# Branch X: queries stacked as high and low parts, doubled keys, and seven gate slots before its attention

### Which function is being tuned?

```python
def memory_cross_attention(zq, mem, mem_g, w_mem_kv, q_g, k_g):
    B, S, _ = zq.shape
    q = rms_norm(zq.reshape(B, S, X_HEADS, X_HEAD_DIM), q_g)
    kv = rms_norm(mem, mem_g) @ w_mem_kv
    k = rms_norm(kv[..., :X_Q].reshape(B, N_MEM, X_HEADS, X_HEAD_DIM), k_g)
    v = kv[..., X_Q:].reshape(B, N_MEM, X_HEADS, X_HEAD_DIM)
    s = jnp.einsum('bqhd,bkhd->bhqk', q, k, preferred_element_type=jnp.float32) * (X_HEAD_DIM ** -0.5)
    p = jax.nn.softmax(s, axis=-1).astype(v.dtype)
    return jnp.einsum('bhqk,bkhd->bqhd', p, v).reshape(B, S, X_Q)
...
        merged = (gates[:, :, 0] * (oa @ wb[BR_A:BR_B])
                  + gates[:, :, 1] * (ob @ wb[BR_B:BR_C])
                  + gates[:, :, 2] * (oc @ wb[BR_C:BR_X])
                  + gates[:, :, 3] * (ox @ wb[BR_X:]))
        x = x + merged @ w_out[l]
```

### Which lines change?

GpSimd writes the normalized keys of all four heads twice, side by side (`KX`), between the two halves of branch C. Eight groups are transposed on TensorE instead of six: four of queries, as before, and four of doubled keys, one for each head. ScalarE copies the high parts and VectorE subtracts to get the low parts: a query's high part on 64 rows and its low part on the other 64, a key's high and low parts as two tiles of 128 rows. A unit's scores are then two single-pass products. Seven slots of the first gate stand between the groups of transposes, so that this gate is cut into 20 slots instead of 13. The split of the last quarter of branch A's output is done one unit later. New tiles lie over others that are no longer used; their places and the longer signals are left out below.

```diff
     "C": Branch("C", 2, 4, HD, 96, 32, 8, 54, 6),
-    "X": Branch("X", 1, 4, HD, 144, 48, 12, 66, 6),
+    "X": Branch("X", 1, 4, HD, 144, 48, 12, 66, 8),
 }
 B_CPREP0 = 12
+X_PARTS = (("K", 0), ("K", 1), ("Q", 0, 0), ("Q", 0, 1), ("Q", 1, 0), ("Q", 1, 1), ("K", 2), ("K", 3))
...
 PER = {"A": 12, "B": 12, "C": 8, "X": 12}
-FRONT = {"A": 5, "B": 0, "C": 5, "X": 0}
+FRONT = {"A": 5, "B": 0, "C": 5, "X": 7}
 FIRST = {"A": 1, "B": 1, "C": 2, "X": 1}
...
         VLX = take("VLX", [P, MT, 4, 2 * HD], F32R)
+        XK0 = take("XK0", [P, 2, MT * P], F32R)
+        take("before_XK1", [P, NTOK])
+        XK1 = take("XK1", [P, 3, 2, MT * P], F32R)
+        take = arena()
+        take("before_XQ0", [P, 2, NT, 256])
+        XQ0 = take("XQ0", [P, 2, NTOK], F32R)
+        take("before_XQ3", [P, NTOK])
+        XQ3 = take("XQ3", [P, NTOK], F32R)
+        take = arena()
+        take("before_KX", [P, 4, NT, 256])
+        KX = take("KX", [P, MT, 4, 2 * HD])
         take = arena()
...
+        xq = (XQ0[:, 0, :], XQ0[:, 1, :], XQ2[:], XQ3[:])
+        def xk(h, lo):
+            return XK0[:, lo, :] if h == 0 else XK1[:, h - 1, lo, :]
         def v_raw(br, it):
...
                         norm_p(l, BR[name], it)
+                        if name == "C" and it == 0:
+                            for t in range(MT):
+                                ins = pool.tensor_copy(KX[:, t, :, :].rearrange("p h (c d) -> p h c d", c=2),
+                                                       mkv[:, t, 0:4 * HD].rearrange("p (h d) -> p h d", h=4)
+                                                       .unsqueeze(2).to_broadcast([P, 4, 2, HD]))
+                            ins.then_inc(x_twice.sem, 1)
                 norm_p(l, BR["X"], 0)
...
                     act.activation(hi[:, i, :], raw[:, i, :], ACT.Copy).then_inc(mw_hi.sem, 1)
-                if u in (14, 16, 18, 20):
+                if u in (14, 16, 18, 21):
                     o_high(l, 0, (u - 14) // 2)
...
                 br = BR["X"]
-                prep_copies(l, br.prep0, [(QT[:, j, c:c + n], P, n) for j in range(2) for c, n in ((0, 512), (512, 256))]
-                            + [(KT[:, j, 0:512], P, 512) for j in range(2)])
+                act.wait_ge(o_out.sem, o_out.at(l, 10))
+                act.sem_inc(passed["act"], 1)
+                for i, (kind, n, *half) in enumerate(X_PARTS):
+                    b = prep_banks[i % 3]
+                    act.wait_ge(prep_t.sem, prep_t.at(l, br.prep0 + i + int(X_PARTS[i] == ("Q", 1, 0))))
+                    if kind == "K":
+                        act.activation(xk(n, 0), b[:], ACT.Copy).then_inc(prep_ev.sem, 1)
+                        continue
+                    c, w = ((0, 512), (512, 256))[half[0]]
+                    act.activation(xq[2 * n][0:HD, c:c + w], b[0:HD, 0:w], ACT.Copy)
+                    act.activation(xq[2 * n + 1][HD:P, c:c + w], b[HD:P, 0:w], ACT.Copy).then_inc(prep_ev.sem, 1)
                 attend(l, br, 0, [(1, 13, fg_mm, 4 * 13 + 3, 14)])
...
                     dve.tensor_tensor(lo[:, i, :], raw[:, i, :], hi[:, i, :], ALU.subtract).then_inc(mw_lo.sem, 1)
-                if u in (15, 17, 19, 21):
+                if u in (15, 17, 19, 22):
                     o_low(l, 0, (u - 15) // 2)
...
                     attend(l, BR["C"], it, [((m + 20) % 2, 7 + m) for m in range(3 * it + 1, 3 * it + 4)])
+                for i, (kind, n, *half) in enumerate(X_PARTS):
+                    b = prep_banks[i % 3]
+                    dve.wait_ge(prep_ev.sem, prep_ev.at(l, BR["X"].prep0 + i))
+                    if kind == "K":
+                        dve.tensor_tensor(xk(n, 1), b[:], xk(n, 0), ALU.subtract).then_inc(prep_lo.sem, 1)
+                        continue
+                    c, w = ((0, 512), (512, 256))[half[0]]
+                    even, odd = xq[2 * n], xq[2 * n + 1]
+                    dve.tensor_tensor(even[HD:P, c:c + w], b[0:HD, 0:w], even[0:HD, c:c + w], ALU.subtract)
+                    dve.tensor_tensor(odd[0:HD, c:c + w], b[HD:P, 0:w], odd[HD:P, c:c + w], ALU.subtract).then_inc(prep_lo.sem, 1)
                 attend(l, BR["X"], 0, [(1, 14)])
...
                         return
+                    if br.name == "X":
+                        pe.wait_ge(prep_lo.sem, prep_lo.at(l, min(31, 30 + u)))
+                        out, q = score_banks[u % 3][:, 0:2 * P], xq[h][:, t * P:(t + 1) * P]
+                        pe.matmul(out, q, xk(h, 0)[:, br.keys(u)], start=True, stop=False)
+                        pe.matmul(out, q, xk(h, 1)[:, br.keys(u)], start=False, stop=True).then_inc(sc_mm.sem, 1)
+                        return
                     pe.matmul(score_banks[u % 3][:, 0:br.window(u)[1] * P], br.q(QT, h, t), br.k(KT, u), start=True, stop=True)\
...
                 br = BR["X"]
-                turns(l, br.prep0,
-                      [(P, x) for j in range(2) for x in halves(lambda t: Z[:, 3, t, j * P:(j + 1) * P])]
-                      + [(P, [mkv[:, t, j * P:(j + 1) * P] for t in range(MT)]) for j in range(2)])
+                pe.wait_ge(x_twice.sem, x_twice.at(l, 0))
+                pe.sem_inc(passed["pe"], 1)
+                for i, (kind, n, *half) in enumerate(X_PARTS):
+                    if i >= 3:
+                        pe.wait_ge(prep_lo.sem, prep_lo.at(l, 24 + i - 3))
+                    b = prep_banks[i % 3]
+                    if kind == "K":
+                        for t in range(MT):
+                            ins = pe.transpose(b[:, t * P:(t + 1) * P],
+                                               KX[:, t, n, :], ident[:])
+                    else:
+                        for c, t in enumerate((range(0, 4), range(4, NT))[half[0]]):
+                            ins = pe.transpose(b[:, c * P:(c + 1) * P], Z[:, 3, t, n * P:(n + 1) * P], ident[:])
+                    ins.then_inc(prep_t.sem, 1)
+                    if i:
+                        for part, m in gate_slots("X", 0, 2)[0][i - 1 - FRONT["X"]]:
+                            gate_part(l, gate_of("X", 0), part, m, 26)
                 attend(l, br, 0, 26)
...
```

More of the change, by code:

```diff
@@ L297, in build @@
         take = small()
+        XQ2 = take("XQ2", [P, NTOK], F32R)
+        take = small()
         wo_hi2a = take("wo_hi2a", [P, 2, 512], F32R)
@@ L512, in build @@
         pq_done = sig("pq_done", NPREP)
-        prep_t = sig("prep_t", 72)
-        prep_ev = sig("prep_ev", 72)
-        prep_lo = sig("prep_lo", 24)
+        prep_t = sig("prep_t", 74)
+        prep_ev = sig("prep_ev", 74)
+        prep_lo = sig("prep_lo", 32)
+        x_twice = sig("x_twice", 1)
         bw_in = [dma_sig(f"bw_in{i}", 4) for i in range(2)]
```

### Where does the old version spend its time?

One profiled execution on the slowest core, in us unless ns is written; L12 is line 12 of the kernel. 1 busy time (PEld: TensorE's weight loads), 2 busy tenths in 40 slices (PEclk: granted clock), 3 DMA queues, 4 the chain that ended last, 5 costly groups with the idle time before them and its releaser, 6 DMA issues.

```text
span 3137.6 us, 46235 instructions
## 1 busy us (share of the span) xinstructions
PE 3021.1 (96%) x16453; PEld 2424.8 (77%) x16453; DVE 2126.6 (68%) x2931; ACT 1938.7 (62%) x2984; POOL 534.3 (17%) x557
## 2 busy tenths in 40 slices
PE   8999999999997999999999999999999979999998
PEld 8888888787886677777698888888878856767776
DVE  5565455764565888888846655556646568888886
ACT  5465555655445777777745656555554457777775
POOL 0021111111221111111000211111113212233222
PEclk9999999999998999999999999999999989999999
DMA  6112111222725999999951121112236269999996
GB/s 206 50 63 73 50 51 47 78 83 95 267 101 195 385 387 388 384 382 389 335 162 40 61 70 53 51 48 81 81 129 241 98 232 385 387 383 379 388 388 240
DMA packets 264750, 620.15 MB, mean 198 GB/s; under 512 B 15344, under 2 KB 80880, under 8 KB 264592
## 3 DMA queue, kind: packets, MB, share of 16 engines
q1 hardware_dynamic: 256064, 588.89, 50.7%
q0 software_dynamic: 7952, 27.08, 3.6%
q10 hardware_dynamic: 576, 2.10, 0.2%
HBM read 558.25 MB, written 59.77 MB: 197 GB/s over the span
## 4 chain that ended last, share of the span: by engine, by line
PE 82%; DVE 7%; ACT 4%; DMA 3%; issue 2%; DVEq 1%; POOL 1%; ACTq 0%; SPq 0%; POOLq 0%
PE bank L2196 17%; PE bank L2198 17%; PE bank L2197 17%; PE bank L2254 14%; PE bank L2285 3%; PE bank L2277 3%; PE bank L2304 2%; PE bank L2305 2%; PE bank L2403 2%; PE bank L2540 1%; PE bank L2405 1%; DMA mraw<-in_w_gate_up_dram 1%; DVE PL L1856 1%; PE bank L2274 1%; DVE nmax L1839 1%
## 5 line engine op out<-in xcount | busy, mean ns | idle before, releaser
L1609 DVE TENSOR_TENSOR mlo<-mraw,wlo 128x2048 fp32r<-128x2048 f32 x160 | 365.9, 2287 | 130.6 <-ACT wlo L1086 129.6
L957 POOL TENSOR_SCALAR PR<-PR,prec 128x256 f32<-128x256 f32 (+2 forms) x336 | 191.7, 571 | 1325.6 <-DVE prec L1876 1325.6
L2197 PE MATMUL bank<-mlo,xsT_hi 128*96 128x512 f32 x1024 | 403.3, 394 | 0.0
L2254 PE MATMUL bank<-hT_hi,whi 128*128 128x512 f32 (+1 forms) x1024 | 368.1, 359 | 6.3 <-ACT fgs L1080 5.7
L1086 ACT ACTIVATE wlo<-mraw 128x2048 fp32r<-128x2048 f32 x158 | 299.7, 1911 | 96.4 <-DMA mraw<-in_w_gate_up_dram 87.8
L2254 PE MATMUL bank<-hT_hi,wlo 128*128 128x512 f32 (+1 forms) x1024 | 358.2, 350 | 0.0
L2254 PE MATMUL bank<-hT_lo,whi 128*128 128x512 f32 (+1 forms) x1024 | 353.5, 345 | 0.0
L1609 DVE TENSOR_TENSOR mlo<-mraw,whi 128x2048 fp32r<-128x2048 f32 x128 | 290.3, 2288 | 29.6 <-ACT whi L1086 24.2
L1262 ACT ACTIVATE PH<-bank 128x256 fp32r<-128x256 f32 (+2 forms) x336 | 159.2, 474 | 212.0 <-PE bank L2305 111.5
L1839 DVE TENSOR_REDUCE nmax<-bank 128x1 f32<-128x512 f32 (+1 forms) x240 | 135.4, 564 | 207.2 <-PE bank L2277 155.0
L1086 ACT ACTIVATE whi<-mraw 128x2048 fp32r<-128x2048 f32 x124 | 236.4, 1907 | 5.8 <-PE bank L2198 5.5
(11 more groups left out here) (349 smaller groups left out, 7822.6 us busy)
## 6 DMA issues: line engine op xcount, KB each, us to landing
mraw<-in_w_gate_up_dram SPq DMA_DIRECT2D x122, 2048.0 KB, 12.6
mraw_d<-in_w_down_dram SPq DMA_DIRECT2D x96, 1024.0 KB, 16.0
wraw<-in_w_in_dram SPq DMA_DIRECT2D x48, 1024.0 KB, 5.7
mraw<-in_w_down_dram SPq DMA_DIRECT2D x32, 1024.0 KB, 17.1
G<-g_cols SPq DMA_DIRECT2D x16, 1536.0 KB, 9.0
g_cols<-fgs SPq DMA_DIRECT2D x64, 256.0 KB, 2.0
mw_raw<-in_w_branch_dram SPq DMA_DIRECT2D x14, 1024.0 KB, 5.1
mraw<-in_w_gate_up_dram SPq DMA_DIRECT2D x12, 1024.0 KB, 9.7
```

The source lines that it names most:

```text
L957: pool.tensor_scalar(PR[:, u % 3, 0:n], PR[:, u % 3, 0:n], prec[:, u % 4:u % 4 + 1], 1.0, ALU.mult, ALU.mult).then_inc(p_norm.sem, 1)
L1609: dve.tensor_tensor(m_lo(pos), m_raw(pos), m_hi(pos), ALU.subtract)\
L2197: pe.matmul(out, lhs_hi, rhs_lo, start=False, stop=False)
L2254: ins = pe.matmul(gate_banks[i % 2][:, 0:n], lhs, rhs, start=m == 0, stop=m == 3 * KD - 1)
```

### How long did it take before?

| | before |
|---|---|
| time, median of 3 runs | 3140.64 us (3140.47 to 3141.59) |
| profiled execution, its own time | 3139.35 us |
| its span | 3137.6 us |
| TensorE products, busy | 3021.1 us (96%) |
| VectorE, busy | 2126.6 us (68%) |
| ScalarE, busy | 1938.7 us (62%) |
| GpSimd, busy | 534.3 us (17%) |
| chain that ended last, TensorE's share | 82% |

### What happened to the run time?

New time over old: 0.9946, so faster.

The changed kernel takes 3123.08 us (3121.24 to 3124.11, six runs) beside 3140.39 us for the kernel before (six runs as well): a ratio of 0.9946 with a 95% interval of 0.9935 to 0.9956, 17.3 us less. The profiled execution has a span of 3119.5 us where the one before had 3137.6 us; the mean granted clock is 0.989 in both.

The account below looks back on a forecast made before the run. TensorE was taken to bound the kernel in branch X's stretch. The terms 9.4 + 1.8 - 2 gave 9.2 us a layer, 18.4 us in two layers, so 3122 us, between 3113 and 3132 us.

Parts of the forecast that it names:

- The scores: Branch X's 24 units per layer: score products fall from 0.62 to 0.23 us, saving 9.4 us a layer.
- The preparation: Before branch X's scores: gate slots fill the time of ScalarE copies; at most 1.8 us a layer won, net of transposes.
- The waits: Among branch X's units: shorter gate parts and ScalarE nearly as loaded as TensorE give back 2 us a layer.
- The slower end, 3151 us: Branch X's units keep old pace through VectorE, ScalarE, GpSimd, preparation exposed: 5 us more a layer, 3151 us; slower's chance 0.04.

### Why the time was right and the reason was not

The time was forecast at 3122 us, 18.4 us less, and measured at 3123.08 us, 17.3 us less. The direction and the sum held. The explanation did not: the three terms of the sum, 9.4 us for the scores, 1.8 us for the preparation and 2 us of new waits, were all off, in ways that cancelled. By the traces a layer gained about 12.4 us at the scores, lost 0.7 us in the preparation and 3.4 us, the rest, to waits, which makes the measured 8.3 us. That the number came out so close is luck.

**The main cause** is that branch X's score products no longer take 64 rows among products of 128 rows. With that alone changed in the kernel before, full fp32 and all else as they were, the kernel took 3126.69 us beside 3141.10 us for the kernel before, timed with it: 14.4 us less, where the whole change brought 17.3 us. Put back alone in the changed kernel (single-pass products on 64 rows), it cost 9.9 us: 3133.02 us beside 3123.08 us.

**The scores, 0.39 us a unit, put down to single-pass products in place of full precision.** This is the step that failed. A score block of 0.62 us on 64 rows was set against one of 0.23 us on 128 rows from branch C, and the whole difference was put down to the kind of product; two things differed, and the shapes in the timelines, 64x256 and 128x256, said so. From the start of the transposes ahead of the scores to the second gate product behind them, a unit (one head on one query tile) took 1.28 us before and 0.69 us after, so 0.59 us. In 21 of a layer's 24 units that is 12.4 us; the first three, whose scores stand in one run, gained next to nothing. Of the 0.59 us, 0.39 us are the rows and 0.20 us the single-pass products: one full fp32 product on 128 rows made it 0.88 us, two single-pass products on 64 rows 1.08 us. The changed kernel with full fp32 products on 128 rows took 3128.47 us, so the single-pass products are worth 5.4 us of the 17.3. The cost of the 64 rows does not lie in one record: in the kernel before, the product starts 0.32 us after the transposes instead of the 0.21 us on full rows, the gate product behind it starts at 0.62 us instead of 0.25 us, and then gives way after 0.34 instead of 0.42 us. Nor do the 64 rows cost anything by themselves: in the kernel before, three full fp32 products in one run took 1.39 us up to the second gate product, and 1.63 us on 128 rows.

The Trainium skill says in "TensorEngine Tiling (Array Packing)", section Key Properties, that changing the tiling mode drains TensorE. The trace agrees in so far as 64-row products next to 128-row ones cost about 0.39 us a unit with either kind of product, while full fp32 ones in a run of their own cost nothing more than on 128 rows; that a drain is how it happens, no run here shows.

**The preparation, said to win 1.8 us a layer.** The copies of 2.7 us that stood on the chain before were not 2.7 us of lost TensorE time: from the first transposes to the first scores, 3.46 us, TensorE was busy for 2.56. Five gate slots in front of the attention of the kernel before, nothing else changed, brought 1.0 us a layer (3138.81 us, an interval that includes no change). The new preparation leaves TensorE idle for 0.74 us and adds eight transposes, 0.9 us, so by the trace it cost 0.7 us where it should have won. What the slots do is to keep the longer preparation from costing more: without them the changed kernel took 3131.93 us, 8.9 us more. TensorE was then idle for much of the preparation and its granted clock fell to 0.50 for a while.

**The waits, allowed 2 us a layer.** TensorE's idle time rose by 2.2 us a layer, near the allowance. About 1 us more is lost in gaps that the modelled ends of products cover: the waits of the weight loads for GpSimd's normalized probabilities rose from 0.4 to 3.8 us, of which 1.4 us are in the idle time already. Two waits make most of the idle time. One pair of transposes early in the stage waits for 1.00 us, with the split of X's values on ScalarE and VectorE just before it on the chain. In the second gate one product waits for 0.94 us until ScalarE has copied an earlier gate result out of PSUM. With the splits of branch A's output cut short in the second gate's units, 0.9 to 1.0 us a layer came back and this second wait fell to 0.65 us, so some of the waits are extra load on ScalarE and VectorE; the first wait stayed. How the rest divides was not separated.

**The slower end, 3151 us**, needed units that keep their old pace on the chain through VectorE, ScalarE and GpSimd. They did not: with full fp32 products on 128 rows in the changed kernel, 0.19 us more a unit, about 4.5 us a layer, made the layer 2.7 us longer. So TensorE's own time still counts, and shorter waits took up the rest.

### What carries over to other kernels?

When a product is replaced by one of another shape, compare the row counts as well as the kind of product, and measure from the operation ahead of it to the second one behind it: a block's own length hides what it does to its neighbours. A stream of 128-row products with short 64-row ones in between is worth a test that only fills the rows; here it brought most of the gain with no added work. That test sums two heads in the scores, so it gives the price and not a kernel to use; a version that fills the rows with zeros, so that the heads stay apart, was not tried, nor one that gathers the 64-row products into longer runs. Work that is moved in front of a stage pays when the preparation there has grown, and hardly when TensorE was already transposing through it.

### What was not expected of the hardware?

Half as many rows made a product dearer, not cheaper, where it stood between 128-row products: 1.28 us against 0.88 us around one full fp32 product, 1.08 us against 0.69 us around two single-pass products. Three full fp32 products in one run took 1.39 us on 64 rows and 1.63 us on 128. On full rows, one full fp32 product and two single-pass products differ by only 0.19 us. And a preparation that left TensorE busy for 0.95 of 3 us was followed by 4 us at a granted clock of 0.50, and gate products started 0.43 us apart where 0.23 us is usual: part of the price of a bare preparation falls on the products behind it.
